# Depthwise convolution, fourth channel tile: from diagonal-matrix products on TensorE to scaled rows on ScalarE added by GpSimd

### What does this kernel compute?

```python
CONV_WIDTH = 31; D_B = 512; N_GROUPS_B = 8
def conformer_conv_mixer(val, gate, conv_w, conv_b, gn_g, gn_b):
    # val, gate: (1, 256, 512); conv_w: (31, 512)
    y = val * jax.nn.sigmoid(gate)
    y = lax.conv_general_dilated(
        y, conv_w[:, None, :].astype(y.dtype), window_strides=(1,),
        padding=[(CONV_WIDTH - 1, 0)],
        dimension_numbers=('NWC', 'WIO', 'NWC'),
        feature_group_count=D_B) + conv_b.astype(y.dtype)
    y = y.reshape(B, S, N_GROUPS_B, GROUP_DIM_B)
    y = layernorm(y, ...)               # per group of 64 channels
    return jax.nn.silu(y.reshape(B, S, D_B))

# in the block, ahead of and beside it:
#   h = modulate(rmsnorm(x), shift1, scale1);  z = h @ w_in + b_in
#   u, v, val, gate = split(z);  y_a = spatial gating of gelu(u), gelu(v)
#   y = concat(rmsnorm(y_a), rmsnorm(y_b));    x = x + gate1 * (y @ w_out)
# the second block's memory keys and values (mem @ w_kv) are computed early, too
```

### What was edited?

ScalarE writes, for each tap, the shifted rows of tile 3 scaled by the tap's weights (128 by 256) into a ring of four tiles in the upper half of `YT`; tap 0 goes with its bias right into `CV`. GpSimd adds the other 30 into `CV` one after the other. TensorE's 31 products, the bank and the copy out of it are gone. The calls of the ScalarE helper stand at the same seven places, five taps each.

```diff
-        DM = tiles(flat2(YT[:, 4:8, :]), 8)
+        SC3 = YT[:, 4:8, :]
...
 (GpSimd)
+            po.wait_ge(s_set, BLK)
+            for j in range(1, TAPS):
+                po.wait_ge(s_scl, j + 1)
+                if j > 1:
+                    po.wait_ge(s_scd, j - 1)
+                po.tensor_tensor(CV[:, 3, :], CV[:, 3, :], SC3[:, j % 4, :], ALU.add).then_inc(s_scd, 1)
...
 (ScalarE)
-            def diagonals(i):
+            def scaled_rows(i):
                 for j in range(5 * i, min(5 * i + 5, TAPS)):
-                    if j >= 8:
-                        ac.wait_ge(s_dp, j - 7)
-                    act(DM[:, j % 8, :], ident[:, :], ACT.Copy, scale=cw[:, 3, j:j + 1]).then_inc(s_dm, 1)
+                    src = YC[:, 3, j:j + 256]
+                    if j == 0:
+                        act(CV[:, 3, :], src, ACT.Identity, scale=cw[:, 3, 0:1], bias=C1[:, CB + 3:CB + 4]).then_inc(s_scl, 1)
+                        continue
+                    if j >= 5:
+                        ac.wait_ge(s_scd, j - 4)
+                    act(SC3[:, j % 4, :], src, ACT.Copy, scale=cw[:, 3, j:j + 1]).then_inc(s_scl, 1)
...
-            ac.wait_ge(s_dp, TAPS)
-            act(CV[:, 3, :], ps[3][:, 0:256], ACT.Identity, bias=C1[:, CB + 3:CB + 4]).then_inc(s_cv3, 1)
...
 (TensorE)
-            def diagonals(i):
-
-                for j in range(5 * i, min(5 * i + 5, TAPS)):
-                    te.wait_ge(s_dm, j + 1)
-                    mm(ps[3][:, 0:256], DM[:, j % 8, :], YC[:, 3, j:j + 256],
-                       start=(j == 0), stop=(j == TAPS - 1)).then_inc(s_dp, 1)
-
             def between_v(i):
...
-                if i:
-                    diagonals(i - 1)
...
-                diagonals(3 + i)
...
-                    te.wait_ge(s_cv3, 1)
+                    te.wait_ge(s_scd, TAPS - 1)
                     mm(ps[3][:, :], blk, CV[:, 0:2, :], start=True, stop=True).then_inc(s_gmp, 1)
```

More of the change, by code:

```diff
@@ L362, in build @@
         s_rp, s_rc = sem("s_rp"), sem("s_rc")
-        s_glu, s_sg, s_yc, s_tap, s_dm, s_dp, s_cv3 = (sem(n) for n in ("s_glu", "s_sg", "s_yc", "s_tap", "s_dm", "s_dp", "s_cv3"))
+        s_glu, s_sg, s_yc, s_tap, s_scl, s_scd = (sem(n) for n in ("s_glu", "s_sg", "s_yc", "s_tap", "s_scl", "s_scd"))
         s_wtp, s_wt, s_e = (sem(n) for n in ("s_wtp", "s_wt", "s_e"))
@@ L808, in _ @@
             ac.wait_ge(s_yc, 4)
-            diagonals(0)
+            scaled_rows(0)
             hi_to(iu + 1 + AHEAD)
@@ L821, in _ @@
             hi_to(iu + 2 + AHEAD)
-            diagonals(1)
+            scaled_rows(1)
             hi_to(iu + 3 + AHEAD)
-            diagonals(2)
+            scaled_rows(2)
             ac.wait_ge(s_t0, T0["u1"])
@@ L829, in _ @@
             hi_to(iw + AHEAD)
-            diagonals(3)
+            scaled_rows(3)
             ac.wait_ge(s_tn, 4)
@@ L836, in _ @@
             hi_to(iw + 1 + AHEAD)
-            diagonals(4)
+            scaled_rows(4)
             ac.wait_ge(s_mn, 7)
@@ L841, in _ @@
             hi_to(iw + 2 + AHEAD)
-            diagonals(5)
+            scaled_rows(5)
             for kk in range(4):
@@ L849, in _ @@
             hi_to(iw + 3 + AHEAD)
-            diagonals(6)
+            scaled_rows(6)
             ac.wait_ge(s_un, S.end["in_w1"])
```

### What does the profiler show before the change?

How to read it: one execution, slowest core, us unless ns; L and a number is a source line. 1 busy time by engine, 2 the same in 40 slices (tenths; PEclk the granted TensorE clock), 3 DMA queues, 4 the chain that set the end, 5 groups by cost and what they waited for, 6 DMA issues and landing times.

```text
span 769.1 us, 13134 instructions
## 1 busy us (share of the span) xinstructions
PE 709.7 (92%) x5455; PEld 561.9 (73%) x5456; DVE 361.4 (47%) x718; ACT 325.2 (42%) x690; POOL 61.2 (8%) x72
## 2 busy tenths in 40 slices
PE   4889999999999999999999999997999999879786
PEld 2685768887999999999988777876875555344352
DVE  2459967447545555444579589444431111111011
ACT  2365734726444443334566895857321111001011
POOL 0400002000000002000000028162000000000000
PEclk9899999989999999999898999999989999989997
DMA  9998979409667644455453346568869999999996
GB/s 335 354 404 336 370 290 334 157 23 375 218 238 240 222 164 166 169 176 164 164 198 132 124 141 196 164 219 356 308 271 422 421 421 419 420 421 419 421 408 216
DMA packets 75683, 211.44 MB, mean 275 GB/s; under 512 B 7463, under 2 KB 34245, under 8 KB 61798
## 3 DMA queue, kind: packets, MB, share of 16 engines
q1 hardware_dynamic: 74578, 209.91, 72.4%
q0 software_dynamic: 800, 0.63, 0.5%
q10 hardware_dynamic: 244, 0.03, 0.0%
HBM read 209.51 MB, written 1.05 MB: 274 GB/s over the span
## 4 chain that ended last, share of the span: by engine, by line
PE 65%; DMA 13%; DVE 10%; ACT 6%; SPq 3%; issue 2%; ACTq 0%; DVEq 0%
PE ps L1974 10%; PE ps L1975 9%; PE ps L1976 9%; PE ps L2699 6%; PE ps L1987 4%; PE ps L1988 4%; PE ps L1989 4%; DMA ring<-in_expert_w_up_dram 4%; DMA ring<-in_expert_w_gate_dram 4%; DVE YT L1341 3%; DVE ring_low L1225 3%; DMA Z<-in_expert_w_up_dram 3%; SPq L457 3%; PE ps L2668 3%; PE ps L2741 3%; DMA ring<-in_w_in_dram 2%
## 5 line engine op out<-in xcount | busy, mean ns | idle before, releaser
L1225 DVE TENSOR_TENSOR ring_low<-ring,HI 128x1024 fp32r<-128x1024 f32 (+1 forms) x119 | 142.0, 1236 | 27.0 <-ACT HI L712 26.9
L712 ACT ACTIVATE HI<-ring 128x1024 fp32r<-128x1024 f32 (+1 forms) x135 | 133.5, 1055 | 29.0 <-DMA ring<-in_w_in_dram 29.0
L1974 PE MATMUL ps<-AH,HI 128*128 128x256 f32 x320 | 90.1, 282 | 0.3 <-DVE Z L1492 0.3
L1976 PE MATMUL ps<-AH,ring_low 128*128 128x256 f32 x320 | 89.6, 280 | 0.0
L1975 PE MATMUL ps<-AL,HI 128*128 128x256 f32 x320 | 89.5, 280 | 0.0
L2699 PE MATMUL ps<-ring,ZM 128*32 128x256 f32 x880 | 72.7, 421 | 13.7 <-DMA ring<-in_expert_w_up_dram 10.7
L1974 PE MATMUL ps<-HI,AH 128*128 128x512 f32 (+1 forms) x176 | 71.7, 407 | 2.0 <-DVE ring_low L1225 1.0
L1975 PE MATMUL ps<-ring_low,AH 128*128 128x512 f32 (+1 forms) x176 | 69.1, 392 | 0.0
L2699 PEld LDWEIGHTS ps<-ring,ZM 128*32 128x32 f32 x880 | 34.6, 120 | 41.2 <-DMA ring<-in_expert_w_up_dram 14.1
L1987 PE MATMUL ps<-AH,HI 128*128 128x256 f32 x192 | 57.7, 301 | 7.3 <-DVE AL L1311 5.7
L1976 PE MATMUL ps<-HI,AL 128*128 128x512 f32 (+1 forms) x160 | 62.6, 391 | 0.0
(11 more groups left out here) (394 smaller groups left out, 1293.6 us busy)
## 6 DMA issues: line engine op xcount, KB each, us to landing
ring<-in_expert_w_up_dram SPq DMA_DIRECT2D x28, 1024.0 KB, 24.7
ring<-in_expert_w_gate_dram SPq DMA_DIRECT2D x27, 1024.0 KB, 26.2
ring<-in_expert_w_down_dram SPq DMA_DIRECT2D x24, 1024.0 KB, 23.9
ring<-in_w_ffn_in_dram SPq DMA_DIRECT2D x20, 1024.0 KB, 6.5
ring<-in_w_in_dram SPq DMA_DIRECT2D x18, 1024.0 KB, 6.0
ring<-in_ada_w_dram SPq DMA_DIRECT2D x16, 1024.0 KB, 9.1
ring<-in_w_ffn_out_dram SPq DMA_DIRECT2D x11, 1024.0 KB, 7.1
ring<-in_ada_w_dram SPq DMA_DIRECT2D x16, 512.0 KB, 11.1
```

The source lines that it names most:

```text
L712: act(HI[:, (i + 1) % UNITS, 0:w], W.view(name)[:, o:o + w], ACT.Copy).then_inc(s_hi, 1)
L1225: tt(W.low(name)[:, o:o + w], W.view(name)[:, o:o + w], HI[:, (i + 1) % UNITS, 0:w].bitcast(F32), ALU.subtract).then_inc(s_lo, 1)
L1974: mm(dst, lh, rh, start=start, stop=False)
L1976: return mm(dst, ll, rh, start=False, stop=stop)
```

### How fast was the old version?

| | |
|---|---|
| timed runs, median | 763.54 us |
| profiled execution, span | 769.1 us |
| PE busy | 709.7 us, 92% |
| DVE (VectorE) busy | 361.4 us, 47% |
| ACT (ScalarE) busy | 325.2 us, 42% |
| POOL (GpSimd) busy | 61.2 us, 8% |
| DVE busy from 60 to 100 us | 40.0 of 40 us |
| PE busy from 60 to 100 us | 39.1 of 40 us |
| POOL busy from 60 to 100 us | 0 us |
| ACT's waits for the diagonal products, L804 on L2184 | 8.8 us, 4 times |

### Did it help?

Run time went up by 1.4%.

The changed kernel took 779.45 us (median of four runs, 770.61 to 784.09) against 763.51 us for the kernel before beside it (761.02 to 765.7). The ratio is 1.0136, with a 95% interval of 1.0071 to 1.0201: slower, though the interval leaves open whether by more than 2%. Some executions of any of these kernels are slower throughout, and the ratios and intervals leave these out, while the medians don't, so a ratio is not the quotient of two medians. Four more runs of the same kernel in a later comparison took 780.18 to 782.32 us, beside 764.26 us for the kernel before (median of 19 runs), ratio 1.0205 (1.0126 to 1.0283).

A forecast was written before the change was run, and what follows sets the result against it. From 59 to 118 us TensorE and VectorE were both taken as full; adds cost VectorE 16 us, its idle time absorbs part, so the end moves 9 us, plus one or two for the clock: 773 us, range 758 to 783.

The forecast's parts named there:

- Each add counts as VectorE time: GpSimd's 30 adds beside VectorE's 93 taps: about 0.65 us each, 19.4 in all, some 3 hidden, 16 us left on VectorE.
- The other side: Strongest way to a faster kernel: scalar_tensor_tensor takes no turns with the adds, giving about 758 us; faster had chance 0.20.
- The three groups of products ahead of the copy: TensorE's products before the transpose at 90.53: removing them saves nothing, as it already waits 0.91 us for VectorE's copy.
- ScalarE's copies grow by little: ScalarE's work on the shifted rows: copies grow by little, and its 8.8 us of waits for TensorE fall away.
- VectorE's 7.30 us of idle time: VectorE's gap after the taps, before the memory tiles' residues: taps end near 118.5, residues start there, not 109.62, 9 us late.
- the delay is carried to the end: VectorE unbroken from the residues to 124.4, on the path: end moves 9 us, lower TensorE clock may add one or two.
- About 6.5 us of TensorE's 13: The three product groups behind the transpose: about 6.5 us would be saved, which VectorE's 7.30 us of idle time could absorb.

### Why was the prediction right, and where it was not?

The prediction was slower, 773 us, with 758 to 783 as the range; measured were 779.45 us at first and 781.68 us in four later runs. The main cause was the one it named: GpSimd's adds and VectorE's taps hold each other up in SBUF, and VectorE's queue is what TensorE waits for here. With the 30 adds taken out of the changed kernel, the time fell from 781.68 to 768.01 us and VectorE's busy time from 375.2 to 362.0 us (361.4 before the change). With 30 such adds put on top of the kernel before, all else kept, it took 783.83 us and VectorE was busy for 372.9 us.

The steps, one by one:

- *Each add counts as VectorE time, 0.65 us, 16 us in all after 3 us that hide.* The mechanism was right, the term too large: VectorE lost 12.9 and 13.8 us in two traces, 0.43 to 0.46 us for each of the 30 adds. An add alone took 0.73 us, so it was longer than forecast, but a tap beside it lost only 0.48 us: taps started every 0.88 us instead of every 0.40, one add to each. The prediction charged the add's whole duration to VectorE. The page "SBUF — State Buffer" of the Trainium skill (section "Who interferes with whom") says that a VectorE instruction with two SBUF inputs contends with a GpSimd instruction that reads SBUF, and one with at most one SBUF input, outside the 2-port perf modes that copies and tensor_scalar can enter, doesn't. The runs agree: with two of the three running sums moved to PSUM, VectorE's excess fell from 13.8 to 3.1 us.
- *The other side: that scalar_tensor_tensor doesn't take turns with the adds.* It does: taps of 475 ns went up to 985 ns beside adds, and twelve of them took 8.70 us instead of 4.83.
- *The three groups of products ahead of the copy save nothing, since the transpose waits for VectorE there.* Right: the wait grew from 0.91 us (2.42 in a second trace of the kernel before) to 15.49 and 14.37 us in the two traces of the changed kernel. Without the adds it was still 6.70 us.
- *ScalarE's copies grow by little, and its waits for TensorE (8.8 us) fall away.* Right: ScalarE is busy for 327.4 us instead of 325.2, and it waits for nothing ahead of the 30 shifted copies of tile 3 that it scales for the adds.
- *VectorE's 7.30 us of idle time ahead of the residues of the memory tiles (`ML`) absorb part, and the residues start 9 us late.* Right, and less late: the idle time is gone, and from VectorE's copy of `CN` to ML it took 16.8 instead of 19.8 us. ML starts 5.6 us late against the start of the stretch in the first trace and 6.1 us in the second; the 3 us to the forecast are the price per add again.
- *From there VectorE runs unbroken and the delay is carried to the end, with one or two us for the clock.* The path was right, and the one or two us for the clock were the term that was too small. The stage from ML to the scaled rows of the first mixer took 20.60 and 22.19 us in the two traces of the kernel before, and 20.89 and 24.57 us in those of the changed one, so up to 4.0 us were added. In the second trace of the changed kernel the 32 products ahead of the memory projection took 3.7 us, at 1.2 GHz, and 2.0 us in the other three. More was lost to the clock in late stretches (below). Around TensorE's long gap the granted clock was 0.71 on average from 80 to 100 us and 0.86 from 100 to 120 us, in the stages of the first trace of the changed kernel:

```profile
80.00:100.00 20.00, 5.21 (x41) 3.20 (x40) 20.00 (x41) 5.82 (x11) 4.00 (x5) 0.71 0.80 321
100.00:120.00 20.00, 18.03 (x140) 13.68 (x140) 20.00 (x39) 12.18 (x25) 8.73 (x11) 0.86 0.54 217
```

  TensorE was busy for 5.21 of the first 20 us, VectorE for all 20.
- *About 6.5 us of TensorE's 13 would count if VectorE didn't stand in the way.* Wrong as a gain in this kernel, and the step that would have failed had the adds been free: without them the kernel took 768.01 us beside 764.26, ratio 1.0037 (0.9998 to 1.0076), no gain. The residues came 4.1 us sooner, and the next stage gave back 5.0: TensorE then needed the last conditioning weights 4.1 us sooner, but the ring slots that they wait for were freed only 1.9 us sooner, as the products that free them stand behind VectorE's copy, which came no sooner, so it waited 2.8 us in two pieces for loads; and 32 products ran at 1.2 GHz (3.74 us for 2.02). With 27 of VectorE's taps left out as well, the wait at the copy was 1.01 us and the time 761.64 us beside 768.19 for the kernel before, ratio 0.9913. So in this stretch work taken from TensorE alone gained nothing, since VectorE was as full. Whether VectorE's work alone was the limit isn't shown: the kernel before wasn't run without those taps.

For the stretch itself the sum came out near: 9 us and one or two were forecast, and from VectorE's first instruction of the convolution input to the first scaled row of the first mixer's output the kernel before took 73.6 and 75.2 us, the changed one 79.4 and 83.7, that is 4.2 to 10.1 us more. Part of that is luck, since the adds' price was 3 us too high and the clock's too low.

The measured difference is larger, 17.4 us by the later medians (781.68 and 764.26). Between the second traces of the two kernels, 17.1 us apart, 8.5 us lie in that stretch, 10.2 us behind it and -1.6 us ahead of it. Of the 10.2 us, 9.8 are TensorE's clock in two late stretches whose instructions the change doesn't touch. VectorE's same instructions around 370 to 440 us took 59.6 us in the second trace of the kernel before, but 65.8 us in its first trace and 65.8 and 65.9 us in the two of the changed kernel; those around 530 to 570 us took 38.6, 42.1, 38.6 and 42.1 us.

How often this happens can be read from the timed runs. The granted clock, averaged over the whole execution, was 0.965 to 0.975 in 16 of the 19 runs of the kernel before and 0.952 to 0.954 in three, which took 770.91 to 774.38 us. In all four runs of the changed kernel beside them it was 0.940 to 0.946; in its four first runs it was 0.942 twice, 0.951 (777.0 us) and 0.959 (770.61 us). The lower clock ahead of the scaled rows takes 0.009 to 0.015 from the average (an estimate from its 0.89 over 79.4 us and 0.84 over 83.7 us against 0.98 over 73.6 us), so the four match the three low ones and not the sixteen. In these runs, then, the changed kernel had the late stretches at 1.2 GHz more often. Against the three runs of the kernel before with the low clock its 781.68 us are 7.3 to 10.8 us more, which is near the forecast; the rest of the 17 is the late clock (an estimate from these medians). The same goes for the 13.7 us that the adds cost: up to the first mixer's scaled rows it is 4.9 to 9.2 us by the traces (74.5 us without the adds), and without them the average clock was 0.952 to 0.968 in eight of ten runs. Why the late stretches come more often, and whether they would in further runs, is open: in a later comparison on another chip 7 of 19 runs of the kernel before had a clock of 0.953 to 0.959, and took 770.09 to 773.02 us.

### What carries over to other kernels?

Before work is moved to an idle GpSimd, look at what VectorE does at that time. If it is full and its instructions read two SBUF tensors, an elementwise operation of GpSimd that reads SBUF can cost VectorE a good part of its own time: here 0.43 to 0.46 us of VectorE for an add that takes 0.73 us alone. Thirty more taps on VectorE itself would have cost it some 12 us (an estimate from twelve taps in 4.83 us), so GpSimd relieved it of nothing. And an engine that is busy for 20 of 20 us need not be the limit: ask what its next wait is on, and whether work taken from it would only lengthen that wait or bring it to weights that haven't landed.

### What was not expected of the hardware?

- With two of VectorE's three running sums in PSUM, the SBUF taps in between didn't lose either (483 ns on average, 475 in the kernel before); GpSimd's adds took 1212 ns on average instead of 906. So in this order nearly all of the waiting fell to GpSimd, and in the changed kernel, where every tap had both inputs in SBUF, most of it to VectorE. What decides it no run here isolates.
- TensorE ran at 1.2 GHz for parts of the stretch from 370 to 430 us in one trace of the kernel before and at 2.4 GHz throughout in another, with TensorE busy for 59.9 and 59.8 of the 60 us. The stage of VectorE's instructions from the first one at 373 us to the one at 439 us took 65.8 us in the one and 59.6 us in the other: 6.2 us with no difference in the program. The six traces of the altered kernels all have the longer form, 65.8 to 65.9 us.
